# A hybrid decoder step on 8 cores: eight x buffers, sums of squares on TensorE alone, a second lower weight half from VectorE, and sample keys and values spread anew

## The chip, the cores and the metric

The kernel runs on the 8 cores of one Trainium2 chip. The metric is the device time in microseconds (us) of the slowest core, as a median of several runs. The profile and the trace are of one execution, and of its slowest core, core 1, where nothing else is said.

## What is computed

One step of a decoder layer for a prompt group (1 x 1024 tokens) and a sample group (8 sequences of 8 new tokens over 4096 past ones). The part that matters here:

```
x = rmsnorm(x) * g                          # mean of squares over 1024 columns, per token
qa, ka, va, qb, kb, vb = split(x @ w_in)    # 8 + 8 heads of width 64
# head group A, stick-breaking:
z = qa.ka * d**-0.5 + b_h
log_1m = where(mask, log_sigmoid(-z), 0)
excl = reverse_cumsum(log_1m) - log_1m
a = where(mask, exp(log_sigmoid(z) + excl), 0);  o_a = a @ va
# head group B: dilated sliding windows, softmax with a relative position bias
# then per-group rmsnorm, output projection, residual, rmsnorm, squared-ReLU MLP, rmsnorm
```

The sample group does the same over keys and values gathered from a paged cache.

## The kernel before

Each core works on two heads of a group at a time, a pair; there are four pairs of stick-breaking heads (0 to 3) and four of dilated ones. The input projection goes by chunks of 128 output columns: the queries q0 to q3, then k0, k1, v0, k2, v1, k3, v2, v3 of group A with the queries of group B between, then the same for B. A key or value chunk is done in three banks of 344 tokens; the edge bank, number 2, comes first and holds the core's own tokens. An item is a chunk and a bank, and it has two halves of 12 matmuls each (`half_item`, L650): for each block of 128 input columns the weight's upper half on x's upper half (`w_hi`, `x_hi`), `w_hi` on `x_lo`, and `w_lo` on `x_hi`. VectorE's `evict` (L1276, L1282) multiplies the result by the inverse root mean square (`pr_root`) on its way out of one of two PSUM buffers; `at_KT` and `at_VT` are its targets.

The halves: ScalarE rounds w to `w_hi` (`split`, L980), and the difference `w_lo` is made by VectorE for the first key chunk (`low`, L1190) and by GpSimd for the 15 others (`low`, L532). ScalarE rounds x to `x_hi` (L992) and squares it (L1003), two blocks of columns in one group; VectorE makes `x_lo` (`x_low_parts`, L1252). x comes in by groups of 344 KB into four buffers (`fi_x`): groups 4 to 7 for bank 0 are loaded ahead, groups 8 to 11 for bank 1 wait until a buffer is free. The sum of the squares over the columns: for the edge bank TensorE adds all eight blocks by a matmul with ones (L917), for the other banks GpSimd first adds two groups (`add_groups`, L554) and their two blocks (L556), and TensorE adds the two results (`add_squares`, L910). ScalarE's `bank_root` takes the root (L1008), VectorE inverts it (`invert`, L1195).

Order: class `Plan` writes one list of steps, and every engine walks it in that order. `put(m, step)` places a step after half item m of the 96 key and value halves (`after`), and inside one half item the steps stand in the order in which they were put, with the exponentials of the dilated pairs last. The steps:

- `score` pp 0 and 1: the two pieces of a pair's scores (L683); for stick-breaking ScalarE then makes two gates a piece. `weigh` pp h: VectorE scans head h's stays (`broken`, L1287) and multiplies (L1290). `turn`, `value`: TensorE transposes the weights (L698) and multiplies by V.
- `kturn` n: VectorE transposes one gathered block of sample keys (L1330). `sk` n and `dk` n: TensorE's sample scores (L754), 16 of group A and then those of group B. Behind every second `sk`, ScalarE makes sample gates (L1072, L1074), and VectorE a copy, two scans and a product (L1337, L1343, L1348). Behind a `dk`, VectorE makes logits (L1392). `snew` is the score of the new tokens.
- `sv`, `so`: the sample group's weights turned, and its products with values that GpSimd gathers into a ring of three buffers (`gather`, L546).

The lines that place the sample steps:

```
for n in range(16 + DU):
    m = 8 + (37 * n) // (15 + DU)
    put(m, *(("sk", n) if n < 16 else ("dk", n - 16)))
    if n + 2 < 16 + DU:
        put(m + 1, "kturn", n + 2)
```

SP's queue issues the loads: own tokens, queries, edge x, the first key weights, constants (`load_small`), x groups 4 to 7, the second key weights, tables, x groups 8 to 11.

Of the kernel before, what the change touches and what calls it, by code (L numbers as in the profile page):

```python
# [6 lines left out]
F32 = mybir.dt.float32  # L7
# [60 lines left out]
class Plan:  # L68


    def __init__(self):
# [22 lines left out]
        for j in range(PAIRS):  # L94
            for pp, k in ((j, SB), (PAIRS + j, DIL)):
# [21 lines left out]
        for n in range(16 + DU):  # L117
            m = 8 + (37 * n) // (15 + DU)
# [32 lines left out]
        for m in after:  # L151

            after[m].sort(key=lambda s: s[0] == "exp")
# [30 lines left out]
def attention_stage(nc, cx, a, t, first, u, d, ps, plan):  # L184
# [50 lines left out]
    NX = 4  # L235
# [13 lines left out]
    own_square, x_edge, x_gained = first["own_square"], first["x_edge"], first["x_gained"]  # L249
# [8 lines left out]
    x_loaded = [sem(f"x_loaded{s}") for s in range(NX)]  # L258
    gain_in, small_in, table_in, offsets_in = sem("gain_in"), sem("small_in"), sem("table_in"), sem("offsets_in")
    x_high, x_split, squared, paired = sem("x_high"), sem("x_split"), sem("squared"), sem("paired")  # L260
# [11 lines left out]
    def wait_low(engine, c):  # L272

        if c == KEYS_AT:
            engine.wait_ge(low_by_vector, 1)
        else:
            engine.wait_ge(low_by_pool, plan.kv_number[c])
# [85 lines left out]
    with nc.Block() as block:  # L363
        @block.sync
        def _(sp):
# [60 lines left out]
            def load_x(g):  # L426
                g -= GROUPS
                if g >= NX:
                    sp.wait_ge(x_split, KC + 2 * (g - NX) + 2)
                    sp.wait_ge(squared, GROUPS + g - NX + 1)  # L430
                sp.dma_start(x_in[:, g % NX, :, :], a["x_groups"][:, 2 * g * BANK:2 * (g + 1) * BANK].rearrange(
                    "p (i n) -> p i n", i=2)).then_inc(x_loaded[g % NX], 16)

# [91 lines left out]
        def _(pool):  # L525
            def low(c):
                n = plan.kv_number[c]
                pool.wait_ge(hi_done, n + 1)
                if n == 1:

                    pool.wait_ge(acc_done, PAIRS)
# [16 lines left out]

            def add_groups(q):

                g = 2 * q + 1
                pool.wait_ge(squared, g + 1)
                x = square[:, g % NX, :, 0:group_width(g)]
                pool.tensor_tensor(x, x, square[:, (g - 1) % NX, :, 0:group_width(g)], ALU.add).then_inc(paired, 1)  # L554
                pool.wait_ge(paired, 2 * (q - GROUPS // 2) + 1)
                pool.tensor_tensor(x[:, 0, :], x[:, 0, :], x[:, 1, :], ALU.add).then_inc(paired, 1)  # L556
# [21 lines left out]
            for s in steps:  # L578
                if s == ("chunk", KEYS_AT + 1):
                    low(KEYS_AT + 1)  # L580
                for g in group_at.get(s, []):
                    if g % 2 and g >= GROUPS:
                        add_groups(g // 2)
                if s == ("item", KEYS_AT, FIRST_BANKS[0]):
# [3 lines left out]
                    pool.wait_ge(own_summed, 1)  # L588
                    pool.dma_start(oh[:, :], a["one_hot"]).then_inc(one_hot_in, 16)
                if s == ("half", KEYS_AT, FIRST_BANKS[1], 1):  # L590
# [18 lines left out]
        def _(pe):  # L609
# [275 lines left out]
            def pick(turn):  # L885
# [5 lines left out]
                for i, x, n in picks(turn):  # L891
# [6 lines left out]
                    for part in range(2):  # L898
# [8 lines left out]
            def add_squares(q):  # L907
                pe.wait_ge(paired, 2 * (q - GROUPS // 2) + 2)
                g = 2 * q + 1
# [1004 lines left out]
```

## Time and profile before

| | |
|---|---|
| median of 3 runs | 530.75 us (530.66 to 531.22) |
| profiled execution | 529.22 us; span of core 1 527.6, of the other cores 519.0 to 527.1 |
| TensorE busy, mean granted clock | 466.2 us (88%), 0.954 |
| VectorE, ScalarE, GpSimd busy | 200.3 (38%), 137.7 (26%), 99.9 (19%) |
| projection matmuls, L650 | 1152 of 344 columns, 321.6 us |
| DMA | 93.62 MB, mean 177 GB/s |

Busy times are those of the slowest core. The granted clock is a share of full speed: 1.0 is 2.4 GHz, 0.5 is 1.2 GHz. Of an engine's idle time the trace names the instruction that ended it, the releaser. From 388 us on the kernel runs its output projection and the MLP, and TensorE's row of the page stays at nine tenths or more.

### The profile page before, as it was taken

To read this page: it belongs to the slowest core of one execution; us is meant where nothing else is said; L and a number is where in the kernel's file an instruction comes from. 1 tells how busy PE (TensorE), PEld (TensorE's weight loads), DVE (VectorE), ACT (ScalarE), POOL (GpSimd) and SP (SyncE) were. 2 spreads that over 40 slices of the span, in tenths; PEclk is the share of its full clock that TensorE was granted. 3 is DMA by queue.
4 is the path that set the end of the run, shared out by engine and by line. 5 is a ranking of instruction groups with operands and counts; after the bars stand their busy time and mean duration, and the time that the engine had idled before them with its cause. 6 is when DMAs were issued, how large, how long until landed. Compare 5 with 4: busy or idle time off the path is not lost. (4 is left out here: it accounts for less than half of the span.)

```text
span 527.6 us, 11305 instructions; the slowest of 8 cores (519.0 to 527.6 us)
## 1 busy us (share of the span) xinstructions
PE 466.2 (88%) x4270; PEld 424.6 (80%) x4270; DVE 200.3 (38%) x357; ACT 137.7 (26%) x278; POOL 99.9 (19%) x76
## 2 busy tenths in 40 slices
PE   3958898898995997999959999798789999999995
PEld 3957587777885887898839888687589999999995
DVE  3685547448357436114333153541221322200002
ACT  3473263162341251302212231341231000000001
POOL 1074422321310304431333521300000000000000
PEclk9997899799997997999979999899989999999998
DMA  7729270854974635446638664003699999998001
GB/s 214 258 58 290 86 209 14 234 151 125 210 223 161 174 115 117 127 135 194 166 123 162 205 164 126 2 7 81 213 334 340 342 344 342 376 347 283 4 0 43
DMA packets 27067, 93.62 MB, mean 177 GB/s; under 512 B 7077, under 2 KB 10405, under 8 KB 22117
## 3 DMA queue, kind: packets, MB, share of 16 engines
q1 hardware_dynamic: 21512, 75.02, 45.4%
q0 software_dynamic: 4816, 17.58, 11.8%
q8 instruction: 37, 0.61, 0.5%
q10 hardware_dynamic: 688, 0.30, 0.2%
q14 instruction: 14, 0.11, 0.1%
HBM read 91.31 MB, written 10.16 MB: 192 GB/s over the span
## 5 line engine op out<-in xcount | busy, mean ns | idle before, releaser
L650 PE MATMUL both_acc<-pr_x_parts,pr_w_hi 128*128 128x344 f32 x768 | 196.2, 341 | 16.0 <-DVE at_KT L1282 11.2
L650 PEld LDWEIGHTS both_acc<-pr_x_parts,pr_w_hi 128*128 128x128 f32 x768 | 135.1, 197 | 27.6 <-issue 25.9
L650 PE MATMUL both_acc<-pr_x_parts,pr_w_lo 128*128 128x344 f32 x384 | 125.4, 329 | 0.0
L650 PEld LDWEIGHTS both_acc<-pr_x_parts,pr_w_lo 128*128 128x128 f32 x384 | 75.2, 196 | 0.0
L532 POOL TENSOR_TENSOR pr_w_lo<-pr_w_raw,pr_w_hi 128x1024 fp32r<-128x1024 f32 x15 | 36.6, 2437 | 87.8 <-ACT pr_w_hi L980 87.7
L1039 ACT ACTIVATE at_wT<-at_turned 128x512 f32<-128x512 f32 x32 | 19.2, 599 | 86.5 <-PE at_turned L698 86.5
L1652 ACT ACTIVATE de_square<-de_x 128x136 f32<-128x136 f32 x8 | 2.1, 309 | 108.9 <-DVE de_x L1664 108.9
L1626 PE MATMUL de_third<-de_h,de_w 128*128 128x136 f32 x256 | 30.0, 279 | 0.0
L1626 PEld LDWEIGHTS de_third<-de_h,de_w 128*128 128x128 f32 x256 | 29.8, 190 | 0.0
L546 POOL DMA_INDIRECT at_ring<-in_cache_sb_v,pr_v_rows x16 | 17.0, 1060 | 64.0 <-PE at_sample L815 46.2
L1282 DVE TENSOR_TENSOR at_VT<-both_acc,pr_root 128x344 f32<-128x344 f32 x24 | 12.2, 509 | 42.9 <-PE both_acc L650 36.7
L1330 DVE STREAM_TRANSPOSE at_kT<-at_ring 128x1024 f32<-128x1024 f32 x21 | 25.9, 1235 | 0.8 <-PE at_sample L754 0.5
L546 POOL DMA_INDIRECT at_ring<-in_cache_sb_k,pr_k_rows x16 | 17.1, 1068 | 46.6 <-DVE at_kT L1330 42.3
L1287 DVE TENSOR_TENSOR_SCAN at_stay<-at_stay 128x1024 f32<-128x1024 f32 x8 | 18.3, 2284 | 16.4 <-ACT at_stay L1025 16.4
L683 PE MATMUL both_scores<-at_KT,at_q 64*128 64x512 f32 x64 | 19.0, 672 | 6.0 <-DVE at_take L1298 6.0
L1626 PE MATMUL both_scores<-de_x_gained,de_w 128*128 128x136 f32 x192 | 23.4, 279 | 0.0
L754 PEld LDWEIGHTS at_sample<-at_kT,pr_qd 128*32 128x32 f32 x672 | 11.2, 115 | 15.1 <-issue 14.9
L1282 DVE TENSOR_TENSOR at_KT<-both_acc,pr_root 128x344 f32<-128x344 f32 x24 | 12.2, 508 | 28.3 <-PE both_acc L650 28.1
L1626 PEld LDWEIGHTS both_scores<-de_x_gained,de_w 128*128 128x128 f32 x192 | 22.8, 190 | 0.0
L754 PE MATMUL at_sample<-at_kT,pr_qd 128*32 128x64 f32 x672 | 14.6, 230 | 9.0 <-DVE at_kT L1330 6.4
L980 ACT ACTIVATE pr_w_hi<-pr_w_raw 128x1024 fp32r<-128x1024 f32 x16 | 17.0, 1064 | 17.2 <-PE both_acc L650 9.2
L698 PE MATMUL at_turned<-keep_consts,at_take 128*128 128x128 f32 x128 | 19.9, 279 | 0.2
(205 smaller groups left out, 641.7 us busy)
## 6 DMA issues: line engine op xcount, KB each, us to landing
de_w<-in_w_rest SPq DMA_DIRECT2D x36, 1024.0 KB, 15.1
pr_w_raw<-in_w_in SPq DMA_DIRECT2D x20, 512.0 KB, 5.5
at_stay<-by_distance SPq DMA_DIRECT2D x8, 512.0 KB, 8.0
out<-in_win_k SPq DMA_DIRECT2D x8, 510.0 KB, 7.2
out<-in_win_v SPq DMA_DIRECT2D x8, 510.0 KB, 4.8
fi_x<-in_x_groups SPq DMA_DIRECT2D x8, 344.0 KB, 9.6
qu_w_query<-in_w_in SPq DMA_DIRECT2D x4, 512.0 KB, 10.5
at_ring<-in_win_k SPq DMA_DIRECT2D x4, 512.0 KB, 6.4
```

The costliest lines, as they stand in the source:

```text
L532: pool.tensor_tensor(out=t["w_lo"][:, n % 2, :], in0=t["w_raw"][:, (c - KEYS_AT) % 2, :], in1=t["w_hi"][:, n % 2, :].bitcast(F32), op=ALU. ...
L546: pool.indirect_dma_start(u["ring"][:, r % 3, :], None, src, bass.IndirectOffsetOnAxis(ap=rows, axis=0))\
L650: last = pe.matmul(acc[:, i % 2, 0:BANK], w[:, kc, :], x[:, kc, cols], start=(kc == 0 and part == 0), stop=(kc == KC - 1 and part == 2))
L683: last = pe.matmul(s_ps[:, h, :], u["q"][rows, pp, :], u["KT"][rows, k_slot(pp), cols], start=True, stop=(k == DIL or p == 0))
L698: last = pe.transpose(t_ps[:, b * P:(b + 1) * P], u["take"][:, h, x:x + P], t["ident"])
L754: last = pe.matmul(out[h * 32:(h + 1) * 32, :], t["qd"][:, k, x, :], keys[:, x, :], start=(b == 0), stop=(b == 1 and stop))
L980: act.activation(t["w_hi"][:, n % 2, :], t["w_raw"][:, (c - KEYS_AT) % 2, :], ACT.Copy).then_inc(hi_done, 1)
L1039: act.activation(u["wT"][:, h, g * 4:(g + 1) * 4, :], t_ps[:, :].rearrange("p (c q) -> p c q", q=P), ACT.Copy)\
L1282: dve.tensor_tensor(dst, acc[:, i % 2, 0:BANK], root[:, cols], ALU.mult).then_inc(acc_out, 1)
L1287: dve.tensor_tensor_scan(back, back, back, 1.0, ALU.mult, ALU.bypass).then_inc(scanned, 1)
L1330: dve.transpose(u["kT"][:, n % 2, :, :].rearrange("p x (j k) -> p j x k", k=32), u["ring"][:, n % 3, :].rearrange("p (j x d) -> p j x d", ...
L1626: last = pe.matmul(out, w[:, c, k, :], x[:, k0 + k, :], start=(first and k == 0), stop=(last_part and k == KC - 1))
```

## The change

1. `fi_x` has eight buffers, and all x groups are issued at the start without a wait. The squares of the last bank have a buffer of their own, `square_late`. On SP's queue the second key weights move ahead of x groups 4 to 7, constants and page numbers behind them.
2. GpSimd's `add_groups` is gone; TensorE sums the squares of every bank by eight matmuls with ones.
3. VectorE makes `w_lo` for the second key chunk too, ahead of x's splits. The splits of groups 4 to 7 stand behind the eviction of the first edge item, and ScalarE's root of the own tokens and VectorE's first inversion stand later. The page rows that the gathers need are made later.
4. Sample keys are spread over 46 half items instead of 37; sample values from half item 55 to 83 instead of 48 to 80. `weigh` of head 1 is put one half item later, and inside a half item `weigh` stands behind the other steps.

```diff
-                    put(start + 3, "weigh", pp, 1)
+                    put(start + 4, "weigh", pp, 1)
...
-            m = 8 + (37 * n) // (15 + DU)
+            m = 8 + (46 * n) // (15 + DU)
...
-            put(48 + 8 * n, "sv", n)
+            put(55 + 27 * 4 * n // 16 - (n > 0), "sv", n)
             for x in range(QUARTERS):
-                put(50 + 8 * n + 2 * x, "so", n, x)
+                put(57 + 27 * (4 * n + x) // 16 - (n == 3), "so", n, x)
...
-            after[m].sort(key=lambda s: s[0] == "exp")
+            after[m].sort(key=lambda s: (s[0] in ("weigh", "even")) + 2 * (s[0] == "exp"))
...
-    group_at["chunk", KEYS_AT + 1] = list(range(GROUPS, 2 * GROUPS))
+    group_at["half", KEYS_AT + 1, FIRST_BANKS[0], 0] = list(range(GROUPS, 2 * GROUPS))
...
             def load_x(g):
                 g -= GROUPS
-                if g >= NX:
-                    sp.wait_ge(x_split, KC + 2 * (g - NX) + 2)
-                    sp.wait_ge(squared, GROUPS + g - NX + 1)
...
-            load_small()
+            load_weights(KEYS_AT + 1)
             for g in range(GROUPS, 2 * GROUPS):
                 load_x(g)
-            load_weights(KEYS_AT + 1)
+            load_small()
+            for g in range(2 * GROUPS, 3 * GROUPS):
+                load_x(g)
             load_offsets()
             load_table()
-            for g in range(2 * GROUPS, 3 * GROUPS):
-                load_x(g)
...
-            sums_after = {("half", KEYS_AT, FIRST_BANKS[1], 0): [2], ("half", KEYS_AT, FIRST_BANKS[1], 1): [3],
-                          ("half", KEYS_AT, FIRST_BANKS[2], 0): [4], ("half", KEYS_AT, FIRST_BANKS[2], 1): [5]}
+            sums_after = {("half", KEYS_AT, FIRST_BANKS[0], 0): 0, ("half", KEYS_AT, FIRST_BANKS[1], 0): 1,
+                          ("half", KEYS_AT + 1, FIRST_BANKS[1], 1): 2}
+
+            def add_squares(n):
+                x, w = (square, square, square_late)[n], group_width(n * GROUPS)
                 for c in range(KC):
...
+                    last = pe.matmul(sums[n], t["ones"][:, :], x[:, c // 2, c % 2, 0:w], start=(c == 0), stop=(c == KC - 1))
...
+                if s == ("item", KEYS_AT, FIRST_BANKS[0]):
+                    bank_root(0)
+                if s == ("item", KEYS_AT + 1, FIRST_BANKS[1]):
+                    bank_root(2)
...
                 if s == ("chunk", KEYS_AT):
                     low(KEYS_AT)
+                    low(KEYS_AT + 1)
+                if s == ("half", KEYS_AT, FIRST_BANKS[1], 0):
                     page_rows()
```

VectorE, from the last eviction of a query chunk (`at_qs`) to the splits of x for bank 0 (`fi_x` x8) and the evictions of the two edge items (`at_KT`). Before:

```order
L1263 TENSOR_TENSOR at_qs<-both_acc,pr_root 128x8
L1190 TENSOR_TENSOR pr_w_lo<-pr_w_raw,pr_w_hi 128x1024
L1204 TENSOR_SCALAR pr_k_rows<-fi_pages,keep_consts 32x8 x8
L1208 TENSOR_SCALAR pr_v_rows<-fi_pages,keep_consts 64x16 x2
L1252 SCALAR_TENSOR_TENSOR pr_x_parts<-fi_x,keep_gains,pr_x_parts 128x344 x8
L1195 RECIPROCAL pr_root<-pr_root 128x208
L1276 TENSOR_TENSOR at_k_new<-both_acc,pr_root 128x8
L1282 TENSOR_TENSOR at_KT<-both_acc,pr_root 128x344
```

And with the change:

```order
L1235 TENSOR_TENSOR at_qs<-both_acc,pr_root 128x8
L1165 TENSOR_TENSOR pr_w_lo<-pr_w_raw,pr_w_hi 128x1024 x2
L1170 RECIPROCAL pr_root<-pr_root 128x208
L1248 TENSOR_TENSOR at_k_new<-both_acc,pr_root 128x8
L1254 TENSOR_TENSOR at_KT<-both_acc,pr_root 128x344
L1224 SCALAR_TENSOR_TENSOR pr_x_parts<-fi_x,keep_gains,pr_x_parts 128x344 x8
```

The second lower half has come in, the page rows have gone further down, and the first eviction stands ahead of the eight splits.

VectorE again, from the sample scan that stands next to head 0 of pair 0 to the eviction that frees a buffer for the first bank of key chunk 2. Before:

```order
L1337 COPY at_stay_s<-at_stay_s 128x2
L1343 SCALAR_TENSOR_TENSOR at_stay_s<-at_stay_s 128x128 x2
L1348 TENSOR_TENSOR at_take_s<-at_take_s,at_stay_s 128x2x128
L1287 SCALAR_TENSOR_TENSOR at_stay<-at_stay 128x1024
L1290 TENSOR_TENSOR at_take<-at_take,at_stay 128x1024
L1330 STREAM_TRANSPOSE at_kT<-at_ring 128x2x16x32
L1282 TENSOR_TENSOR at_VT<-both_acc,pr_root 128x344
L1287 SCALAR_TENSOR_TENSOR at_stay<-at_stay 128x1024
L1290 TENSOR_TENSOR at_take<-at_take,at_stay 128x1024
L1330 STREAM_TRANSPOSE at_kT<-at_ring 128x2x16x32
L1282 TENSOR_TENSOR at_VT<-both_acc,pr_root 128x344
```

And with the change:

```order
L1309 COPY at_stay_s<-at_stay_s 128x2
L1315 SCALAR_TENSOR_TENSOR at_stay_s<-at_stay_s 128x128 x2
L1320 TENSOR_TENSOR at_take_s<-at_take_s,at_stay_s 128x2x128
L1259 SCALAR_TENSOR_TENSOR at_stay<-at_stay 128x1024
L1262 TENSOR_TENSOR at_take<-at_take,at_stay 128x1024
L1254 TENSOR_TENSOR at_VT<-both_acc,pr_root 128x344
L1302 STREAM_TRANSPOSE at_kT<-at_ring 128x2x16x32
L1259 SCALAR_TENSOR_TENSOR at_stay<-at_stay 128x1024
L1262 TENSOR_TENSOR at_take<-at_take,at_stay 128x1024
L1254 TENSOR_TENSOR at_VT<-both_acc,pr_root 128x344
```

The rows read nearly alike, and what moved is the step that the sample scan belongs to: before it is sample score 3, put a half item ahead of the pair's second score piece; with the change sample score 3 stands in the same half item, behind that piece and ahead of `weigh`. One transposition between the scans and the last eviction is gone.

## Rows read from the trace of the kernel before

**Rows 1.** TensorE's waits: total us, times, longest us.

```profile
PE both_acc L650 <- DVE at_KT L1282: 11.2, 3, 5.6
PE at_sample L754 <- DVE at_kT L1330: 6.4, 2, 6.0
PE both_acc L650 <- POOL pr_w_lo L532: 4.8, 2, 3.5
PE at_sample L754 <- DVE at_logit L1392: 3.1, 3, 2.2
...
PE at_misc L794 <- ACT at_V L1048: 1.1, 1, 1.1
```

**Rows 2.** Stretches: length, PE, PEld, DVE, ACT, POOL busy, clock, DMA share, GB/s.

```profile
40.65:45.80 5.15, 5.15 (x16) 4.68 (x17) 3.44 (x9) 0.13 (x1) 1.32 (x2) 0.50 1.04 303
55.06:60.00 4.94, 4.94 (x47) 3.90 (x48) 2.99 (x9) 0.00 (x0) 2.75 (x6) 0.65 0.27 74
93.50:100.50 7.00, 5.82 (x22) 5.79 (x23) 3.66 (x8) 0.60 (x1) 2.82 (x3) 0.51 0.91 298
161.80:168.70 6.90, 3.12 (x41) 2.98 (x42) 6.22 (x12) 1.15 (x4) 0.00 (x0) 0.51 0.25 72
202.80:209.60 6.80, 6.25 (x82) 5.90 (x74) 2.43 (x14) 0.75 (x4) 1.66 (x1) 0.50 0.72 181
```

**Rows 3.** TensorE's timeline from 40 to 56: start, us, instruction, [idle before <- releaser].

```profile
40.65 0.91 PE L650 MATMUL both_acc<-pr_x_parts,pr_w_hi 128*128 128x344 f32 x2 [5.58 <-DVE at_KT L1282]
...
46.97 0.48 PE L650 MATMUL both_acc<-pr_x_parts,pr_w_hi 128*128 128x344 f32 x2
47.29 0.31 PE L650 MATMUL both_acc<-pr_x_parts,pr_w_lo 128*128 128x344 f32 x1
47.44 0.74 PE L910 MATMUL both_scores<-fi_square,keep_ones 128*128 128x344 f32 x2
...
48.33 0.32 PE L650 MATMUL both_acc<-pr_x_parts,pr_w_lo 128*128 128x344 f32 x1
...
55.06 0.55 PE L650 MATMUL both_acc<-pr_x_parts,pr_w_hi 128*128 128x344 f32 x2 [3.11 <-DVE at_KT L1282]
```

**Rows 4.** Timelines of VectorE, GpSimd and ScalarE, 26 to 45.

```profile
28.41 10.04 DVE L1252 SCALAR_TENSOR_TENSOR pr_x_parts<-fi_x,keep_gains,pr_x_parts 128x344 fp32r<-128x344 f32 x8 [2.14 <-ACT pr_x_parts L992]
...
42.12 2.04 DVE L1252 SCALAR_TENSOR_TENSOR pr_x_parts<-fi_x,keep_gains,pr_x_parts 128x344 fp32r<-128x344 f32 x4
...
28.04 2.38 POOL L532 TENSOR_TENSOR pr_w_lo<-pr_w_raw,pr_w_hi 128x1024 fp32r<-128x1024 f32 x1 [25.77 <-ACT pr_w_hi L980]
...
26.77 1.06 ACT L980 ACTIVATE pr_w_hi<-pr_w_raw 128x1024 fp32r<-128x1024 f32 x1 [4.83 <-DMA pr_w_raw<-in_w_in]
...
32.91 1.05 ACT L992 ACTIVATE pr_x_parts<-fi_x,keep_gains 128x344 fp32r<-128x344 f32 x2
...
34.53 1.05 ACT L992 ACTIVATE pr_x_parts<-fi_x,keep_gains 128x344 fp32r<-128x344 f32 x2
```

**Rows 5.** Timelines of VectorE and TensorE around pair 0 of stick-breaking, 78 to 95.

```profile
78.86 0.17 DVE L1337 COPY at_stay_s<-at_stay_s 128x2 f32<-128x2 f32 x1 [1.41 <-ACT at_stay_s L1074]
...
80.10 0.43 DVE L1348 TENSOR_TENSOR at_take_s<-at_take_s,at_stay_s 128x256 f32<-128x256 f32 x1
83.52 2.29 DVE L1287 TENSOR_TENSOR_SCAN at_stay<-at_stay 128x1024 f32<-128x1024 f32 x1 [2.99 <-ACT at_stay L1025]
85.91 1.23 DVE L1290 TENSOR_TENSOR at_take<-at_take,at_stay 128x1024 f32<-128x1024 f32 x1
...
80.58 0.56 PE L650 MATMUL both_acc<-pr_x_parts,pr_w_hi 128*128 128x344 f32 x2
...
94.68 0.62 PE L650 MATMUL both_acc<-pr_x_parts,pr_w_hi 128*128 128x344 f32 x1 [3.53 <-POOL pr_w_lo L532]
```

**Rows 6.** Timelines of VectorE and GpSimd in pair 2, 154 to 158.

```profile
155.03 3.17 DVE L1290 TENSOR_TENSOR at_take<-at_take,at_stay 128x1024 f32<-128x1024 f32 x1
...
154.67 2.45 POOL L532 TENSOR_TENSOR pr_w_lo<-pr_w_raw,pr_w_hi 128x1024 fp32r<-128x1024 f32 x1 [17.70 <-ACT pr_w_hi L980]
```

More of the change, by code:

```diff
@@ L248, in attention_stage @@
     x_own, x_in, square, oh, fd = (first[n] for n in ("x_own", "x", "square", "one_hot", "distances"))
-    own_square, x_edge, x_gained = first["own_square"], first["x_edge"], first["x_gained"]
+    own_square, x_edge, x_gained, square_late = (first[n] for n in ("own_square", "x_edge", "x_gained", "square_late"))
     edge_loaded = [sem(f"edge_loaded{s}") for s in range(2)]
@@ L937, in _ @@
                         add_own_squares()
-                    if s == ("half", KEYS_AT, FIRST_BANKS[0], 0):
-                        add_edge_squares()
-                    for q in sums_after.get(s, []):
-                        add_squares(q)
+                    if s in sums_after:
+                        add_squares(sums_after[s])
                 elif s[0] == "spread":
@@ L993, in x_high_parts @@
                         .then_inc(x_high, 1)
[L994 removed]
+                if g == GROUPS:
                     act.wait_ge(summed, 1)
[L997 to L1003 removed]
+                if g == 2 * GROUPS:
+                    act.wait_ge(own_split, KC)
+                    act.wait_ge(x_split, KC)
+                squares = square if g < 2 * GROUPS else square_late
+                act.activation(squares[:, g % GROUPS, :, 0:w], x, ACT.Square).then_inc(squared, 1)
             def bank_root(n):
[L1006 removed]
+                act.wait_ge(summed, n + 1)
                 start, end = root_parts[n + 1]
@@ L1142, in _ @@
                 act.activation(x_hi[:, c, OWN0:T], x_own[:, c, :], ACT.Copy, scale=t["gain"][:, c:c + 1]).then_inc(own_high, 1)
-            act.wait_ge(own_summed, 1)
-            act.activation(root[:, OWN0:T], own_sums, ACT.Sqrt, bias=t["eps"][:, 0:1], scale=1.0 / D_MODEL).then_inc(rooted, 1)
             for s in steps:
@@ L1147, in _ @@
                     x_high_parts(g)
-                    if g % GROUPS == 1 and g > GROUPS:
-                        bank_root(g // GROUPS - 1)
+                    if g == 1:
+                        act.wait_ge(own_summed, 1)
+                        act.activation(root[:, OWN0:T], own_sums, ACT.Sqrt, bias=t["eps"][:, 0:1], scale=1.0 / D_MODEL)\
+                            .then_inc(rooted, 1)
+                    if g == 2 * GROUPS + 1:
+                        bank_root(1)
+                if s == ("item", KEYS_AT, FIRST_BANKS[0]):
+                    bank_root(0)
+                if s == ("item", KEYS_AT + 1, FIRST_BANKS[1]):
+                    bank_root(2)
                 if s == ("chunk", KEYS_AT - 1):
@@ L1468, in _ @@
                     low(KEYS_AT)
+                    low(KEYS_AT + 1)
+                if s == ("half", KEYS_AT, FIRST_BANKS[1], 0):
                     page_rows()
@@ L1762, in decoder_step @@
                 first = allot(early, "sbuf", "fi", {
-                    "keys": ([P, 2, T],), "x": ([P, 4, 2, BANK],), "square": ([P, 4, 2, BANK],), "x_own": ([P, KC, OT],),
-                    "x_edge": ([P, KC, OWN0 - 2 * BANK],)})
+                    "keys": ([P, 2, T],), "x": ([P, 8, 2, BANK],)})
+                with ExitStack() as late:
+                    first.update(allot(late, "sbuf", "fi", {"square_late": ([P, 4, 2, BANK],)}))
+                first.update(allot(early, "sbuf", "fi", {
+                    "x_own": ([P, KC, OT],), "x_edge": ([P, KC, OWN0 - 2 * BANK],)}))
                 with ExitStack() as own:
-                    first.update(allot(own, "sbuf", "fi", {"own_square": ([P, KC, OT],)}))
+                    first.update(allot(own, "sbuf", "fi", {"square": ([P, 4, 2, BANK],), "own_square": ([P, KC, OT],)}))
                 first.update(allot(early, "sbuf", "fi", {
```

75 lines of the change are left out of this document (22 added, 53 removed).

## The prediction

> **What bounds the kernel now.** I read the page first: TensorE is busy 88% of the span, no other engine above 38%, and from about 388 us on its column is solid, so that the end of the program only passes on what was gained or lost before. Time can therefore be won in two ways: where TensorE stands still, and where it runs slow. The list of TensorE's waits [rows 1] gives the first: 11.2 us behind evictions on VectorE (three waits, the longest 5.6), 6.4 behind key transpositions, 4.8 behind lower weight halves made by GpSimd, 3.1 behind the sample group's logits, 1.1 behind a copy of V. The table of stretches [rows 2] gives the second: after several of these waits the granted clock is 0.50 to 0.51, the 1.2 GHz level, with TensorE busy 5.15, 5.82, 3.12 and 6.25 us in it, and once it is 0.65. Matmuls at 0.50 take twice as long, so half of that busy time is lost: 2.6, 2.9, 1.5 and 3.1 us; 4.94 at 0.65 loses 1.7. The timeline shows the first case: the matmul pair at 40.65 comes after 5.58 us of idling and takes 0.91 us; the pair at 46.97 takes 0.48 [rows 3].
>
> Why is that eviction late at 40? Not because its own input is late. VectorE has eight splits of x ahead of it, 10.04 us long, while four of the same kind at 42.12 take 2.04 [rows 4]. The long ones lie beside GpSimd's subtraction for the lower weight half (2.38 us) and its additions of squares, so VectorE and GpSimd hold each other up there.
>
> I sum against the profiled execution (529.22 us); the median of the runs, 530.75, is 1.5 above it, and the difference is carried over to the median.
>
> **Start, up to the first score.** Before, 10.0 us are waits: 1.3 for the second lower half (4.8 less the 3.5 at 94.68 [rows 1, 5]), 5.6, and 3.1 at 55.06; with 2.6 and 1.7 of slow clock that is 14.3. In the change VectorE makes the second lower half straight behind the first (this wait goes: the weights are loaded ahead of x), the eviction of the first edge item stands ahead of the splits, and GpSimd's four pairs of additions are gone, so that a split should cost 0.5 to 0.6 us. What is late next is ScalarE: it writes the upper halves and the squares, one group in 34.53 − 32.91 = 1.62 us [rows 4], and four of them after the root of the edge bank end some 1.8 us after TensorE could start the first bank. So 1.8 us of wait stays; from both sides, nothing if the groups start before that root is due, 3.5 if x lands two groups later. I take 1.8, as ScalarE's pace is what the rows show, and no slow clock behind it, because the 1.3 us wait had none.
> The queues bear this out. On SP's queue the second weights move ahead of the first four x groups, and constants and page numbers behind them: the bytes up to the last of the four are those that stood ahead of the weights before, or fewer, and the weights had landed when ScalarE split them at 26.77 [rows 4]. So x is there by then, and the four further x groups, issued without a wait for free buffers, are needed only for the third bank. On GpSimd's queue the first three gathers now stand behind page rows that VectorE makes after its splits, about where they were issued before, since GpSimd has lost the additions ahead of them; their cover is that the first sample score is four half items away, and if it goes a sample score waits for a transposition, up to the 2 us that four splits took.
> TensorE pays for the additions: 16 products of 344 columns in place of 4. With one sum between, the step from one lower-half matmul to the next is 48.33 − 47.29 = 1.04 us, and 0.47 is the step without (46.97 to 47.44) [rows 3]: 0.57 each, 12 × 0.57 = 6.9 us, all on the path; nothing covers it. Result: 14.3 − 1.8 − 6.9 = **5.6 us won**.
>
> **Pair 0 of stick-breaking.** Here the change adds a wait. Before, VectorE starts the scan of head 0 at 83.52, 2.9 us after score piece 1 has ended (80.58), because nothing stands ahead of it [rows 5]. Now the sample keys come first: ScalarE's four short activations (1.2 us, an estimate from the 1.41 that VectorE idled for them ahead of 78.86) and VectorE's copy, scan and product, from 78.86 to 80.53, 1.7 us. Queued behind them are scan and product (2.29 + 1.23, 3.6 with the gap), the eviction (0.5), a transposition (1.2), head 1's 3.6 and the eviction that the next key item needs (0.5): 2.9 + 1.2 + 1.7 + 3.6 + 0.5 + 1.2 + 3.6 + 0.5 = 15.2 us. Before, that item starts at 94.68, 14.1 us after the score, held by GpSimd. So 1.1 are lost, and 0.6 for a sample score that now lies in this stretch; the slow clock (2.9) stays. **−1.7**. If GpSimd's subtraction for the next weights falls on the sample product or on the head's, it is more: the product beside it at 155.03 takes 3.17 us in place of 1.23 [rows 5, 6]; −3.6.
>
> **Pairs 1 and 2.** In pair 1 the wait of 2.5 (11.2 − 5.6 − 3.1) grows to 3.1, as the sample score that stood ahead of it has moved away, and at 3.1 the trace has shown 0.65 of the clock [rows 2, 3]: −0.6 − 1.7 = **−2.3**; bounds −0.6 and −4. In pair 2 TensorE loses 6.0 + 1.5 us today, behind a product slowed to 3.17 and two transpositions in a row. With the keys spread over 46 half items in place of 37 only one transposition stands there: gate 2.9, 3.6, eviction and copy 0.8, sample scan 1.7, transposition 1.2, 3.6, eviction 0.6 = 14.4 us, against some 11.8 us of TensorE's own work (three half items of 1.9, a query chunk of 2.0, turns, values and sample scores). 2.6 of wait and 1.7 of clock remain: 7.5 − 4.3 = **+3.2**; with a slowed product +1.2.
>
> **Pair 3 and after.** Three waits on logits, 3.1 us [rows 1], and 3.1 of slow clock [rows 2] come from dilated sample scores that were crowded against the pair's scans. They move to later half items; 1.7 us at the new tokens' score remains: **+4.5** (bounds +1 if the clock falls again, +6.2). The wait of 1.1 on the copy of V goes with the later sample values: **+1.1**. The dilated pairs' first score waits for GpSimd's padding of a bias, a chain that the change does not touch; sample values now sit in other half items there, and I set them at nothing, as TensorE has no slack to cover or lose by it (bounds ±1).
>
> **Sum.** 5.6 − 1.7 − 2.3 + 3.2 + 4.5 + 1.1 = 10.4 us. 530.75 − 10.4 = **520.4 us**.
>
> **The clock, weighed.** The row at 40.65 has TensorE waiting 5.58 us on a VectorE eviction of PSUM and coming back at 0.50 [rows 2, 3]. The Trainium skill, page "TensorE: Matmul & The Clock Gate", section "Loop structure matters more than you think", says that VectorE copying a result out of PSUM does not break TensorE's warmth. By that rule the new waits would cost their length alone; the trace disagrees at 5.58 us, and at 3.1 in part.
>
> **Rivals.**
> 1. The new waits cost more: the products of pairs 0 and 2 meet GpSimd (1.9 and 2.0 more), pair 1 loses 4 and pair 3 wins only 1. 10.4 − 1.9 − 2.0 − 1.7 − 3.5 = 1.3: 529.5 if all come, 525 if half do. For it: GpSimd's subtraction is woken by the same event, the end of ScalarE's split, that follows the gate. Against: three of its four places are not in the same order as before. 0.18 for 524 to 529.6.
> 2. The clock stays at 2.4 GHz behind the new waits, in pairs 0, 1 and 2, since none is over 3.1 us: 2.9 + 1.7 + 1.7 = 6.3 more, 514. The rule of the Trainium skill, page "TensorE: Matmul & The Clock Gate", section "Loop structure matters more than you think", would bring it about. For it: the 2.5 us wait falls in no slow stretch of mine. Against: the waits of 3.5 and 3.1 did. 0.14.
> 3. Slower. Every scan and product of VectorE that now stands later meets a GpSimd subtraction or gather: one mechanism, at eight heads, 3.17 − 1.23 = 1.94 us each [rows 6], 15.5 us in all, all on the path, since an eviction that TensorE waits for is behind each: 520.4 + 15.5 = 536. It decides from six of eight on (520.4 + 11.6 = 532). For it: every pair has its subtraction nearby. Against: in the trace one head of eight is hit. 0.10. The Trainium skill, page "SBUF — State Buffer", section "Who interferes with whom", states the rule behind it: a VectorE instruction with two SBUF inputs and a GpSimd instruction that reads SBUF shut each other out. The trace agrees in the row at 155.03.
> 4. The change does not do what it says at the start: splits still cost 1.25 us each (10.04 / 8), or x comes late, and the first bank waits 5.6 again with its slow clock, while the sums cost 6.9. 5.6 becomes −0.8 (5.6 − 3.8 − 2.6): 526.8. 0.08, as the additions are gone from GpSimd in any case; it is inside the range.
>
> **Numbers.** Forecast, 516 to 524: 0.50. The range of 8 in 10 goes from 513 (rival 2 and a little) to 530 (rival 1 in full); what is left out is rival 3 and the tails. A measurement of this kernel tells 0.2%, 1.06 us, from no change: 529.7 to 531.8. Faster 0.84, same 0.05, slower 0.11: rival 3, and a rival 1 that goes beyond its bounds.
>
> **What would show it.** Right: no wait on a lower half near 30; the first bank's eviction wait under 2.5 us and clock near 1 from 34 to 60; 16 square sums of 0.57; first score of pair 0 some 6 to 8 us earlier; a new wait of about 3 us at the first turn of pair 0; in pair 2 a wait under 3.5 where 6.0 stood; no logit waits beyond one; TensorE's total of waits smaller by some 8 us. Wrong: splits above 1 us, products of 3.17 at several heads, slow stretches of the clock as many as before, or the first score no earlier.

## The result

The change makes the kernel faster by a bit less than 1%: 526.55 us (median of 20 runs, 523.35 to 554.29) against 530.93 (20 runs), a ratio of 0.9908 with a 95% interval of 0.9888 to 0.9928, which is 4.9 us. The forecast was 520.4 in a range of 513 to 530. The time lies in the range, but the gain is less than half of the 10.4 us that the sum gave. Executions in which some cores run some per cent longer at a lower granted clock are left out of the ratios, which leaves only two of e1, one of e2, none of e3 and two of e4, so a mean span of the undisturbed cores stands beside the times: 523.5 us for the kernel before (523.6 beside e5 to e8, 522.7 beside e9 to e12), 520.3 for the change.

TensorE's list of waits in the profile of the change (total us, times, longest us) answers to [rows 1]:

```profile
PE both_scores L663 <- DVE at_take L1270: 7.9, 1, 7.9
...
PE both_acc L630 <- DVE at_KT L1254: 7.2, 2, 4.0
PE at_turned L678 <- DVE at_take L1262: 5.7, 2, 4.8
...
PE both_acc L630 <- DVE pr_x_parts L1224: 1.9, 1, 1.9
...
PE at_sample L734 <- DVE at_logit L1364: 1.2, 1, 1.2
```

The waits of [rows 1] on a lower weight half and on key transpositions are gone. A turn waits 4.8 us, and the longest wait of all, 7.9 us, stands at a dilated pair's score piece. That wait is not new. In the kernel before it was as long as the longest wait on a key transposition, on a line of the same list that the rows ahead of the prediction leave out:

```profile
PE both_scores L683 <- DVE at_take L1298: 6.0, 1, 6.0
```

The start is as forecast. TensorE's and VectorE's timelines of the change, 28 to 41 us, against [rows 3, 4]:

```profile
32.95 0.84 PE L630 MATMUL both_acc<-pr_x_parts,pr_w_hi 128*128 128x344 f32 x2 [1.95 <-DVE pr_x_parts L1224]
...
36.45 4.79 PE L891 MATMUL both_scores<-fi_square,keep_ones 128*128 128x344 f32 x16
40.82 0.74 PE L630 MATMUL both_acc<-pr_x_parts,pr_w_hi 128*128 128x344 f32 x2
```

```profile
28.28 3.00 DVE L1224 SCALAR_TENSOR_TENSOR pr_x_parts<-fi_x,keep_gains,pr_x_parts 128x344 fp32r<-128x344 f32 x6
31.53 1.06 DVE L1224 SCALAR_TENSOR_TENSOR pr_x_parts<-fi_x,keep_gains,pr_x_parts 128x344 fp32r<-128x344 f32 x2 [0.25 <-ACT pr_x_parts L963]
```

Eight splits take 4.1 us instead of 10.0, the first bank starts at 32.95 instead of 40.65 after a wait of 1.95 (1.8 forecast), and eight sums (two matmul records each) take 40.82 − 36.45 = 4.37 us, 0.55 each (0.57 forecast).

Where the time went after that is best seen by stretches between the first matmuls of score pieces. The table is worked out from the two profiled executions, as a mean over the eight cores: length of the stretch, TensorE's idle times over 0.15 us in it, the one that ends it included, and the time lost to the lower clock, which is half of the time that TensorE was busy at 1.2 GHz. It runs from the first matmul to the start of the last. Piece "s10" is pair 1's first, "s51" pair 5's second; pairs 0 to 3 are stick-breaking, 4 to 7 dilated.

```
                   before                 change
             us   waits  clock      us   waits  clock
start-s00  63.77  11.31  4.16     58.20   2.69  0.85
s00-s10    31.79   3.94  2.57     32.18   5.03  2.40
s10-s20    37.16   3.07  0.43     38.09   3.20  2.35
s20-s30    41.64   6.17  2.45     37.84   4.15  1.68
s30-s40    53.47   3.82  2.50     52.48   2.43  2.32
s40-s50    22.06   0.00  0.00     23.26   0.00  0.00
s50-s51    11.53   4.51  0.00     14.07   7.34  0.00
s51-end   247.09  10.46  5.92    249.94  11.21  5.83
sum       508.51  43.27 18.04    506.06  36.05 15.45
```

Start: 5.6 us won. Pair 2 (s20 to s30): 3.8 won. Pair 3 (s30 to s40): 1.0 won where 5.6 were forecast, counting the copy of V. At s51 2.8 us of wait are new. The rest of what s40 to the end grows by is mostly TensorE's own work, of which the stretches s00 to s30 have lost 2.7 us: sample scores and values that stood earlier now stand there. (Without waits and slow clock TensorE's work grew by 7.4 us in all, 6.6 of it the twelve added sums.)

In pair 0 the added wait came at the first turn. VectorE's, GpSimd's and TensorE's timelines of the change, 77 to 91, against [rows 5]:

```profile
77.55 0.17 DVE L1309 COPY at_stay_s<-at_stay_s 128x2 f32<-128x2 f32 x1 [5.11 <-ACT at_stay_s L1044]
...
78.79 2.35 DVE L1320 TENSOR_TENSOR at_take_s<-at_take_s,at_stay_s 128x256 f32<-128x256 f32 x1
81.07 2.28 DVE L1259 TENSOR_TENSOR_SCAN at_stay<-at_stay 128x1024 f32<-128x1024 f32 x1
83.45 1.23 DVE L1262 TENSOR_TENSOR at_take<-at_take,at_stay 128x1024 f32<-128x1024 f32 x1
```

```profile
78.47 2.39 POOL L526 TENSOR_TENSOR pr_w_lo<-pr_w_raw,pr_w_hi 128x1024 fp32r<-128x1024 f32 x1 [4.32 <-ACT pr_w_hi L951]
```

```profile
84.93 1.08 PE L678 MATMUL at_turned<-keep_consts,at_take 128*128 128x128 f32 x4 [4.76 <-DVE at_take L1262]
...
86.96 4.00 PE L619 MATMUL both_acc<-fi_x_gained,pr_w_raw 128*128 128x136 f32 x16
90.59 0.78 PE L630 MATMUL both_acc<-pr_x_parts,pr_w_hi 128*128 128x344 f32 x2
```

The sample product takes 2.35 us beside GpSimd's subtraction, where it took 0.43 before; this is the dearer of the forecast's two cases for this pair. The Trainium skill, page "SBUF — State Buffer", section "Who interferes with whom", lets two-input VectorE work and GpSimd's reads shut each other out, and the row agrees. In pair 3 the same product takes 2.33 us at 188.11. In pair 2 the product of a head meets a subtraction once more, as in [rows 6]; VectorE and GpSimd in the change:

```profile
151.01 3.17 DVE L1262 TENSOR_TENSOR at_take<-at_take,at_stay 128x1024 f32<-128x1024 f32 x1
```

```profile
149.60 3.50 POOL L526 TENSOR_TENSOR pr_w_lo<-pr_w_raw,pr_w_hi 128x1024 fp32r<-128x1024 f32 x1 [4.38 <-ACT pr_w_hi L951]
```

So three products are slowed on each of the eight cores, where the kernel before has two: that head's, and a sample product of 2.32 us in pair 1, which the prediction did not count. That is rival 1's mechanism, in the two pairs that it named; rival 3, which needed it at six heads, did not come.

The longest wait hangs on a chain. ScalarE's, SP's and GpSimd's timelines of the change, 239 to 264:

```profile
239.18 1.15 ACT L1002 ACTIVATE at_take<-at_take,at_top 128x1024 f32<-128x1024 f32 x1
...
240.62 0.66 ACT L1062 ACTIVATE at_wT_s<-at_misc 128x256 f32<-128x256 f32 x2 [0.20 <-PE at_misc L774]
241.16 1.16 ACT L1002 ACTIVATE at_take<-at_take,at_top 128x1024 f32<-128x1024 f32 x1
...
242.29 1.06 ACT L951 ACTIVATE pr_w_hi<-pr_w_raw 128x1024 fp32r<-128x1024 f32 x1
```

```profile
243.50 2.85 POOL L526 TENSOR_TENSOR pr_w_lo<-pr_w_raw,pr_w_hi 128x1024 fp32r<-128x1024 f32 x1 [1.84 <-ACT pr_w_hi L951]
...
260.18 3.73 POOL L558 TENSOR_TENSOR at_stay<-at_stay,pr_pad 128x896 f32<-128x896 f32 x2 [10.06 <-DMA at_stay<-by_distance]
```

```profile
246.43 0.34 SPq L448 DMA_DIRECT2D pr_w_raw<-in_w_in  x1
247.22 1.47 SPq L373 DMA_DIRECT2D at_stay<-by_distance  x2
```

ScalarE makes the two exponentials of pair 4's heads, then splits the next weights; GpSimd makes their lower half; only then SP's queue, which waits for that half to load the weights after it, comes to the load of pair 5's bias (`at_stay`); GpSimd pads it, VectorE uses it on score piece 0, and piece 1 starts. The new places of the sample values put a copy of turned sample weights (L1062) between the two exponentials.

### The profile page after: what moved, and what is told of

Same layout as the page of the kernel before. It is cut to its first block and busy times, and to the rows that moved or that the text cites. A ratio compares the mean times of both kernels' runs of the same rounds, so it can differ in the third digit from the quotient of the medians.

```text
span 524.4 us, 11339 instructions; the slowest of 8 cores (519.2 to 524.4 us)
## 1 busy us (share of the span) xinstructions
PE 472.5 (90%) x4294; PEld 429.0 (82%) x4294; DVE 192.1 (37%) x358; ACT 137.1 (26%) x278; POOL 88.5 (17%) x67
## 3 DMA queue, kind: packets, MB, share of 16 engines
q0 software_dynamic: 4816, 17.58, 11.9%
## 5 line engine op out<-in xcount | busy, mean ns | idle before, releaser
L526 POOL TENSOR_TENSOR pr_w_lo<-pr_w_raw,pr_w_hi 128x1024 fp32r<-128x1024 f32 x14 | 35.4, 2529 | 61.4 <-ACT pr_w_hi L951 61.3
L1254 DVE TENSOR_TENSOR at_VT<-both_acc,pr_root 128x344 f32<-128x344 f32 x24 | 12.3, 511 | 43.3 <-PE both_acc L630 33.7
L540 POOL DMA_INDIRECT at_ring<-in_cache_sb_v,pr_v_rows x16 | 15.3, 957 | 48.1 <-PE at_sample L795 38.0
L678 PEld LDWEIGHTS at_turned<-keep_consts,at_take 128*128 128x128 f32 x128 | 16.6, 148 | 7.3 <-issue 6.7
L1603 PE MATMUL de_third<-de_x_gained,de_w 128*128 128x136 f32 x160 | 19.5, 279 | 0.0
L558 POOL TENSOR_TENSOR at_stay<-at_stay,pr_pad 128x896 f32<-128x896 f32 x8 | 15.0, 1895 | 26.5 <-DMA at_stay<-by_distance 26.5
## 6 DMA issues: line engine op xcount, KB each, us to landing
qu_w_query<-in_w_in SPq DMA_DIRECT2D x4, 512.0 KB, 10.4
```

Of the source, the lines that this page charges most:

```text
L526: pool.tensor_tensor(out=t["w_lo"][:, n % 2, :], in0=t["w_raw"][:, (c - KEYS_AT) % 2, :], in1=t["w_hi"][:, n % 2, :].bitcast(F32), op=ALU. ...
L540: pool.indirect_dma_start(u["ring"][:, r % 3, :], None, src, bass.IndirectOffsetOnAxis(ap=rows, axis=0))\
L558: last = pool.tensor_tensor(x, x, t["pad"][:, :], ALU.add)
L678: last = pe.transpose(t_ps[:, b * P:(b + 1) * P], u["take"][:, h, x:x + P], t["ident"])
L1254: dve.tensor_tensor(dst, acc[:, i % 2, 0:BANK], root[:, cols], ALU.mult).then_inc(acc_out, 1)
L1603: last = pe.matmul(out, w[:, c, k, :], x[:, k0 + k, :], start=(first and k == 0), stop=(last_part and k == KC - 1))
```

## The experiments

**e1: the change with the old step list.** All four edits of `Plan` undone, the start kept.

```diff
-                    put(start + 4, "weigh", pp, 1)
+                    put(start + 3, "weigh", pp, 1)
-            m = 8 + (46 * n) // (15 + DU)
+            m = 8 + (37 * n) // (15 + DU)
-            put(55 + 27 * 4 * n // 16 - (n > 0), "sv", n)
+            put(48 + 8 * n, "sv", n)
-                put(57 + 27 * (4 * n + x) // 16 - (n == 3), "so", n, x)
+                put(50 + 8 * n + 2 * x, "so", n, x)
-            after[m].sort(key=lambda s: (s[0] in ("weigh", "even")) + 2 * (s[0] == "exp"))
+            after[m].sort(key=lambda s: s[0] == "exp")
```

> The change without its new order of steps: x buffers, sums on TensorE, lower halves and loads are the change's, the step list is that of before. Theory (the start wins 5.6 us on the mean core and more on the cores that waited longest for the second lower half; the new order gives nothing or costs some us): 522 to 525 us, TensorE's wait at the second dilated pair's second score piece back to 4 to 6 us, the 6.0 us wait in pair 2 back. Rival (the order wins the 4.8 us that the prediction gave it, and the start little): 529 to 531 us.

525.90 and 529.62 us, mean span 520.2 (the change: 520.3). On the cores' mean the wait at s51 is 5.24 us and pair 2's stretch (s20 to s30) 42.6 us, its wait 7.15, both as the theory had them. Beside this start the order wins nothing that the mean span shows: against e1 the change has 2.3 us less of waits and slow clock from s00 to s40, and 2.1 more at s51. Whether the theory's 522 to 525 holds two times can't say.

**e2: the new step list alone**, on the kernel before.

> The kernel before with the new order of steps alone. Theory: 531 to 535 us, pair 2's wait 6.0 falls to about 4, the wait at the second score piece of the second dilated pair grows by 2 to 3 us. Rival (the order wins 4.8 us): 526 us.

526.67 us, the rival's number, but a single time; mean span 521.0, where the kernel before has 523.5 on the same chip. By the mean span it is neither: the order wins some 2.5 us there, half of what the rival has and against the theory's sign. Pair 2's wait falls to 4.58 (mean of six cores), and the wait at s51 grows from 4.51 to 5.89.

**e3 and e9: the bias load taken out of the chain.** SP's queue reaches the load at the first exponential step of the pair, ahead of the weights' load; its own wait, for the logits that free the buffer, is unchanged.

```diff
-                if s[0] == "turn" and s[1] >= PAIRS - 1 and s[2:] == (0, 0) and s[1] + 1 < 2 * PAIRS:
+                if s == ("turn", PAIRS - 1, 0, 0):
+                    load_bias(0)
+                if s[0] == "exp" and s[2] == 0 and s[1] + 1 < 2 * PAIRS:
                     load_bias(s[1] + 1 - PAIRS)
```

> The change, with the load of the next dilated pair's bias put on SP's queue at the first exponential step of the pair, ahead of the weights' load that waits for GpSimd's lower half. Theory (the 7 to 8 us wait at the second score piece is the chain exponential, split, lower half, weights, bias load, padding): the load is issued some 8 us earlier, the wait falls under 1 us, 519 to 521 us. Rival (the load itself is slow there, as gathers and weights share the queues, or the next wait takes its place): 524 to 527 us.

> The change with the early bias load again, on the chip of the three others: 515 to 517 us; it is what they are compared with.

e3: mean span 510.5, no time that counts. The same kernel as e9: 516.03 us, 0.9737 of the kernel before (0.9692 to 0.9782), mean span 510.4. The waits between s50 and s51 fall from 7.34 to 0.49 us, none of it at s51, and 2.5 us of slow clock behind (5.83 to 3.31 from s51 to the end) go with them. GpSimd's timeline of e9:

```profile
250.66 0.94 POOL L542 DMA_INDIRECT at_ring<-in_cache_sb_v,pr_v_rows  x1 [1.74 <-PE at_sample L797]
251.62 3.75 POOL L560 TENSOR_TENSOR at_stay<-at_stay,pr_pad 128x896 f32<-128x896 f32 x2
```

The padding now stands right behind a gather, with no wait for a DMA. The theory holds, and the win is larger than it asked, since the clock came too.

**e4: without the sort** that puts scans last in a half item.

```diff
-            after[m].sort(key=lambda s: (s[0] in ("weigh", "even")) + 2 * (s[0] == "exp"))
+            after[m].sort(key=lambda s: s[0] == "exp")
```

> The change without the sort that puts the stick-breaking scans behind the other steps of a half item. Theory (the first turn of pair 0 waits 4.8 us because sample gate and sample scan stand ahead of the head's scan): that wait falls to under 2 us, but the eviction of the next key item still stands behind both heads, so that 0 to 2 us are won: 524.5 to 526.5 us. Rival (GpSimd's subtraction is what makes the wait): the wait stays over 3.5 us and the time 526 to 527 us.

527.73 and 530.32 us; mean span 524.9, 4.6 us over the change, against theory and rival alike. Pair 0 is 1.2 us shorter, near what the theory had: its first turn waits 2.1 us (core 3) in place of 4.8, and an eviction behind it 3.0. But the stretches of pairs 1 to 3 lose: their waits grow by 1.4, 2.8 and 2.6 us. So the sort pays in these pairs; that it does so because sample work would else be queued behind a scan is argued, not shown.

**e5: GpSimd adds the squares again** for the two later banks, TensorE sums four results instead of 16 products.

```diff
+            def add_groups(q):
+                g = 2 * q + 1
+                pool.wait_ge(squared, g + 1)
+                buf = square if g < 2 * GROUPS else square_late
+                x = buf[:, g % GROUPS, :, 0:group_width(g)]
+                pool.tensor_tensor(x, x, buf[:, g % GROUPS - 1, :, 0:group_width(g)], ALU.add).then_inc(paired, 1)
...
+                last = pe.matmul(sums[g // GROUPS], t["ones"][:, :], buf[:, g % GROUPS, 0, 0:group_width(g)], start=(q % 2 == 0),
+                                 stop=(q % 2 == 1))
```

The places of the sums and of the last bank's root go back with it.

> The change with GpSimd adding the squares of the first two banks again, so that TensorE has 4 products with ones there instead of 16. Theory (TensorE pays 6.9 us for the sums, and the additions slow VectorE's splits only where they overlap): TensorE's work up to the first score falls by 6.9 us, the wait at the first bank grows from 2 to 4 us and the second bank waits 1 to 3 us for its root, so that the first score comes 1 to 4 us earlier: 523 to 526 us. Rival (without the additions on TensorE the old waits of 5.6 and 3.1 us with their slow clock come back whole): first score 0 to 2 us later than in the change, 526 to 529 us.

528.48 us (0.9973, 0.9948 to 0.9998); the first score 5.4 us later than in the change (63.65 against 58.20), which is the rival and more. TensorE's waits and VectorE's splits for the first bank in e5, slowest core:

```profile
PE both_acc L644 <- DVE at_KT L1278: 12.8, 3, 5.6
...
PE both_acc L644 <- DVE pr_x_parts L1248: 5.8, 1, 5.8
```

```profile
28.26 8.12 DVE L1248 SCALAR_TENSOR_TENSOR pr_x_parts<-fi_x,keep_gains,pr_x_parts 128x344 fp32r<-128x344 f32 x8
```

With GpSimd's additions the eight splits take 8.1 us in place of 4.1, the first bank waits 5.8 us for one of them, and the second bank 5.6 us for an eviction. So the 6.6 us of TensorE work for sums are what frees VectorE, and they pay.

**e6: the second lower half by GpSimd again**, its weights still loaded ahead of x.

```diff
                 if s == ("chunk", KEYS_AT):
                     low(KEYS_AT)
-                    low(KEYS_AT + 1)
...
+                if s == ("chunk", KEYS_AT + 1):
+                    low(KEYS_AT + 1)
```

The last two lines stand in GpSimd's program, which also waits for the query chunks first, as before the change.

> The change with the second lower weight half made by GpSimd again, the weights still loaded ahead of x. Theory (this wait was long on four of the cores because their weights landed late behind x; with the load moved, where it is made matters little): a wait of 1 to 2 us on every core at that point, first score 0.5 to 1.5 us later, 526.5 to 528 us. Rival (GpSimd's subtraction also slows VectorE's splits beside it, so that the first bank waits too): first score 3 us or more later.

523.80 us (0.9897, 0.9850 to 0.9944), mean span 519.1: no slower than the change, and no wait for a lower half at that point on any core; the first score is 0.3 us later. Both expectations were too high. The engine does not matter here, which leaves the earlier load; that was not tried alone.

**e7: the new tokens' score two half items later**, on top of e3.

```diff
-        put(45, "snew")
-        put(46, "factors")
+        put(47, "snew")
+        put(48, "factors")
```

> The change with the early bias load, and the new tokens' score put two half items later. Theory (in pair 3 two short waits, 1.0 us at the first turn and 1.2 at this score, together keep the clock at its lower level; without the second the clock stays up): that wait goes, the slow clock of the stretch falls from 2.3 us of loss to under 1, 2 to 3.5 us less than with the early load alone, which is to come out at 515 to 518 us. Rival (the wait at the turn alone brings the clock down): 1 us less.

514.91 us (0.9718, 0.9679 to 0.9758), mean span 509.4, on a chip where the kernel before has 523.6 (e9 to e12: 522.7). In s30 to s40 the waits do not fall (2.70 us against 2.43), since a turn waits in the score's place, but the loss to the clock falls from 2.13 to 1.28. That is nearer to the rival's 1 us; the theory of the clock is not shown.

**e8: pair 0's scans sorted as before**, the others as in the change, on top of e3.

```diff
-            after[m].sort(key=lambda s: (s[0] in ("weigh", "even")) + 2 * (s[0] == "exp"))
+            after[m].sort(key=lambda s: (s[0] in ("weigh", "even") and s[1] > 0) + 2 * (s[0] == "exp"))
```

> The change with the early bias load, and pair 0's scans sorted as before the change (ahead of the sample scan of their half item), the other pairs as in the change. Theory (the kernel without the sort had 1.2 us less in pair 0 and 1 to 3 us more in each of pairs 1 to 3): 1 to 1.5 us less than with the early load alone: 514 to 517 us. Rival (the sort matters only where a sample scan is ready first; in pair 0 the eviction waits as long): no difference, 515.5 to 518 us.

515.91 us (0.9724, 0.9680 to 0.9767), mean span 509.3. The stretch from piece 01 to s10 is 0.8 us shorter than in e9 (25.90 against 26.66). The time can't tell it from e9.

**e10: the old step list with the early load**, which is e1 and e3 together.

> The kernel with the old step list (start as in the change), with the early bias load. Theory (the new order does win some 4 to 5 us up to the dilated pairs, and the wait for the bias, which is a chain of its own, takes it back): 519 to 521 us, 3 to 5 us slower than the change with the early load. Rival (the new order wins nothing by itself): as fast, within 1 us.

518.64 us (0.9779, 0.9729 to 0.9829) against e9's 516.03: 2.6 us slower, mean span 512.3 against 510.4. Between theory and rival, and the intervals of the ratios overlap. By the mean span the order is worth 1.9 us with the chain out of the way; with the chain in place it was worth nothing in e1 and 2.5 us in e2.

**e11: the kernel before with the early load.**

> The kernel before with the early bias load. Theory: its wait of 4.5 us (mean of the cores) at that score piece goes, with 2 us of slow clock behind it: 523 to 525 us. Rival (in the kernel before the load would meet other transfers): 527 us or more.

521.25 us, 0.9837 (0.9781 to 0.9893). Three lines in place of one win some 8 us on the kernel before, 6.7 by the mean span (516.1), more than the change under study (4.9 and 3.2). TensorE's wait of e11 at the score piece:

```profile
PE both_scores L685 <- DVE at_take L1300: 1.7, 1, 1.7
```

It is 1.7 where it was 6.0; the waits on evictions (11.1), key transpositions (6.4), lower halves (4.9) and logits (3.1) ahead of it stand as they were.

**e12: e3, e7 and e8 together.**

> The change with all three edits: early bias load, the new tokens' score two half items later, pair 0's scans sorted as before. Theory (their wins lie in different stretches and add): 1.5 to 2.5 us less than the early load alone, 513 to 515 us. Rival (a wait won in pair 0 is given back at the next eviction): 514.5 to 516 us.

514.62 us, 0.9707 (0.9659 to 0.9755), mean span 508.0, 2.4 below e9: the lowest ratio here, 2.9% under the kernel before and some 2% under the change. In s30 to s40 the clock's loss is 0.43 and in pair 0 it is 1.01. Against the kernel before on the same chip the mean span is 14.7 lower, in e7 14.2, in e8 14.3 and in e9 12.3; whether e7's and e8's gains add can't be told at this size.

## Why the forecast was off

The chain of the bias load, from eight-core means of the profiled executions: us after the first matmul of piece 41 (pair 4's second).

```
                     before   e1     change   e9
first exponential      5.57   5.57    5.57    5.57
ScalarE's split done   8.90   8.90    9.75    9.75
lower half done       11.41  11.41   12.74   12.74
bias load issued      11.93  12.28   13.61    5.26
padding starts        22.25  23.00   26.04   16.56
TensorE at s51        23.02  23.02   23.97   24.42
s51 starts            27.53  28.27   31.31   24.42
```

In the change the copy between the exponentials costs 0.85 us, GpSimd's subtraction 0.48 and the issue 0.35 more, and from issue to padding it took 12.4 us instead of 10.3 in this execution (10.8 to 11.2 in e2, e4, e5 and e6, where the chain up to the issue is the same or nearly so). TensorE comes 0.95 later. So of the 2.8 us that the wait grew by, some 1.4 are this execution's: the wait at s51 is 5.75 to 6.07 us in e2, e4, e5 and e6, 1.2 to 1.6 over the kernel before. In e9 the padding stands behind a gather and waits no more for the load.

Point by point, against the steps of the forecast:

1. **Start, 5.6 us: right.** 63.77 − 58.20 = 5.6 on the mean core, 5.7 on core 1. Its reason, that GpSimd's additions stretch VectorE's splits, is shown by e5. Of the two reasons given for the wait on the second lower half, e6 rules out the engine and leaves the earlier load. One size was off: behind the 1.95 us wait the clock did fall on four of the cores (cores 1, 3, 4, 6), at a mean of 0.85 us.
2. **Pair 0, −1.7, and pair 1, −2.3: near in size, in pair 0 by luck.** Waits and clock grow by 0.9 us in pair 0 and 2.1 in pair 1 (together 10.01 to 12.98), against 1.1 and 2.3. In pair 0 the dearer case came, which the forecast priced at −3.6. It had put the wait at the eviction that the next key item needs and the slow clock behind that; TensorE waited at the first turn instead and ran the query chunk behind it at 0.50 while VectorE finished, so that the key item at 90.59 did not wait at all.
3. **Pair 2, +3.2: right in sign, in size by luck.** The stretch is 3.8 us shorter, 1.0 of it TensorE's work that moved away; waits and clock fell by 2.8 (8.62 to 5.83), by 2.2 on core 1. The sum of 14.4 us left out the slowed product, which came, 3.17 us on every core; for that case the forecast had +1.2. The last wait is 4.0 where 2.6 was worked out.
4. **Pair 3 and the copy of V, +5.6: the step that failed.** Waits and clock fell by 1.6 us (6.32 to 4.75), by 2.8 on core 1. The term that was mis-sized is the slow clock: 3.1 us were to come back, as 1.7 us of wait would leave the clock alone. The waits fell by 1.4 us (2.5 forecast; a turn's new 0.98 stands against it), but of the clock's loss only 0.2 came back on the mean core (2.50 to 2.32) and 1.4 on core 1; on the mean core there were no 3.1 to win. Behind waits of 0.98 and 1.21 us, 1.8 us apart, the clock was at 0.50 on seven of the eight cores. TensorE's timeline in pair 3 and, columns as in [rows 2], the slow stretches behind the waits of pairs 0 to 3 in the change:

```profile
194.23 0.63 PE L678 MATMUL at_turned<-keep_consts,at_take 128*128 128x128 f32 x4 [0.98 <-DVE at_take L1262]
196.07 0.31 PE L734 MATMUL at_sample<-pr_kT_new,pr_qd 128*32 128x8 f32 x16 [1.21 <-DVE at_logit L1364]
...
197.32 0.92 PE L630 MATMUL both_acc<-pr_x_parts,pr_w_hi 128*128 128x344 f32 x2
```

```profile
84.20:91.00 6.80, 6.07 (x53) 5.60 (x54) 5.87 (x6) 0.60 (x1) 2.16 (x1) 0.50 0.18 41
114.90:121.70 6.80, 5.94 (x48) 5.43 (x49) 0.98 (x5) 0.91 (x4) 0.00 (x0) 0.50 0.34 93
162.70:166.10 3.40, 3.40 (x45) 2.94 (x43) 0.07 (x1) 0.52 (x1) 0.00 (x0) 0.50 0.70 156
196.90:200.30 3.40, 3.40 (x18) 3.40 (x13) 3.30 (x4) 0.74 (x4) 0.00 (x0) 0.50 0.49 137
```

5. **"A chain that the change does not touch … I set them at nothing": the other step that failed.** Core 1 waited 6.0 us on it before, so TensorE had something to lose there. The chain was touched, at ScalarE's queue (0.85 us), at the subtraction and at the issue, its load took 2.1 us longer, and TensorE waited 2.8 us more in this execution, 1.2 to 1.6 more in four others that keep the change's sample steps, against bounds of ±1. That the load's place on SP's queue makes this wait is shown by e9 and e11. How much of the order's gain it takes back is not settled: e1 against the change says all of it, e2 against the kernel before says little.

In these two executions points 4 (5.6 − 1.6) and 5 make 4.0 + 2.8 = 6.8 us of the 8 by which the mean core's 2.45 (508.51 − 506.06) misses 10.4. Over all executions the mean span fell by more, 3.2 us (523.5 to 520.3), and the rest of the metric's 4.9 is the slowest core's. Before, in the profiled execution, the four cores that waited 1.3 to 3.8 us for the second lower half (1, 3, 5 and 6) were the four slowest, 523.7 to 527.6, and the others stood at 519.0 to 521.2; in the change all eight lie between 519.2 and 524.4. The forecast was summed on core 1 alone and could not see this. Of the rivals, the first (slowed products, pair 3 winning only 1) came in three of its four terms, and 526.55 lies in its 524 to 529.6; but its products cost less than priced, and the wait at s51 is not in it. The second, in which the clock stays up, is refuted by the stretches above: behind the waits of pairs 0, 1 and 2 every core lost 1.5 us or more to the lower clock. What the Trainium skill, page "TensorE: Matmul & The Clock Gate", section "Loop structure matters more than you think", says of VectorE's copies out of PSUM stands there for a loop whose next matmuls follow immediately. Here TensorE stood still for 4.0 us until an eviction in pair 2 was done, and the stretch behind it, from 162.70 to 166.10, has a granted clock of 0.50.

What stays open: why from the issue of the bias load to the padding it takes 8.9 to 11.9 us on the cores of the kernel before and 11.9 to 13.1 in the change, why the clock fell behind the same waits on some cores and not on others, and how much of pair 3's slow clock each of the two short waits makes: e7 took one away, and another wait came in its place.

## What to carry to other kernels

- One of the longest waits on the list deserves its own chain before any forecast, also where the change is elsewhere: follow it back to an issue in a queue, and ask what stands ahead of that issue. Here one load stood behind a weights' load that waited for another engine, and taking it out was worth more than the whole change.
- A chain is untouched only if none of the queues that it passes gets new work. Here moved steps put a copy of 0.85 us between two activations of a chain that the forecast set at nothing.
- A sum can come out near for the wrong reason: in pairs 0 and 2 the slowed product that the forecast left out of its sum did come, and other terms made up for it. Compare the terms, and not only their sum.
- Time a change on the mean core and on the slowest core apart, when a wait differs from core to core.

## What the runs showed of the hardware

- Short waits can be followed by the lower clock, and the same waits are not always: in pair 3 of the change each core's waits sum to 2.4 us, the longest of core 1 being 1.21, and the loss to a clock of 0.50 is 3.3 to 3.4 us on four cores, 1.7 on three and nothing on one. The 1.95 us wait at the start, the same on all eight cores, was followed by it on four.
- The same two loads of 512 KB took 8.9 to 11.9 us from issue to padding on the eight cores of the kernel before, and 11.9 to 13.1 in the change. In e9 and e11 the same count, 11.3 us on nearly all cores and 14.2 on all, is not the load's: there the padding starts right behind a gather that waits for TensorE.
- Two-input work of VectorE takes longer beside GpSimd's: eight splits 8.1 us in e5 and 4.1 in the change, a sample product 2.35 us beside a subtraction and 0.43 without, a head's product 3.17 and 1.23.
